# A two-layer hybrid decoder on eight cores: sample keys against states with the states streamed instead of loaded as weights, a third dense PSUM bank, first loads moved, and a new interleaving

### What is the reference?

```python
u = y * (1 + sc_m) + sh_m
proj = einsum('bld,de->ble', u, w_in)            # q, k, v, z, b, a
y, conv_new = causal_conv(qkv, conv0, conv_w)
...
# prompt: chunks of 64 tokens
A = where(strict, einsum('bhncd,bhnsd->bhncs', kb, k) * decay, 0.0)
sol = triangular_solve(A + eye(C), rhs)
def step(S, inp):
    v_new = val - einsum('bhcd,bhde->bhce', kc, S)
    o = einsum('bhcd,bhde->bhce', qd, S) + einsum('bhcs,bhse->bhce', al, v_new)
    S = S * gl[..., None, None] + einsum('bhcd,bhce->bhde', kd, v_new)
# sample: the same rule for one token; needs S0^T k and S0^T q per row and head
...
y = layer_norm(DN_ALPHA * y + ga_m * h, ln_g[i, 0], ln_b[i, 0])
y = layer_norm(DN_ALPHA * y + ga_f * swiglu(u, ffn_w_up[i], ffn_w_down[i]), ln_g[i, 1], ln_b[i, 1])
```

### What was edited?

1. Sample states. The weight is now a small 128x32 tile: for 4 rows at a time GpSimd multiplies the key and query columns of one key head by a 16x16 identity pattern, so that row b's columns stand at place b and the others are zero. The state moves: 128 tiles of 128x256 fp32 (one row, the two value heads of one key head), accumulated over 8 rows in a dense bank, then over both halves of the rows on VectorE into a row tile, and at the end turned by 16 transposes. It was 256 weight loads of 128x128 with 2 columns each.
2. Three dense banks (6, 7, 2) instead of two. The sum of squares is now one dense step of 8 matmuls in a row; its squares go to the `uf` tile.
3. The first block of x is loaded straight into `y` in the setup, ahead of the sample rows and the pooling state, and isn't loaded a second time; the pooling sums leave the setup; two state copies from HBM to HBM move to the end of the samples' work.
4. The decay's exponential: VectorE subtracts the column first, then one 512-wide exponential; it was four of 128 with a bias each.
5. Output and down products are split into two steps each, and all TURNS strings are new.

```diff
+NDB = 3
...
 def dbank(key):
-    return PS[6 + DIDX[key] % 2]
+    return PS[DBANK[DIDX[key] % NDB]]
...
-def sample_ks(it):
-    bb, q4 = it // 4, it % 4
-    w.wait_ge(*V_S.at(0, "q1"))
-    w.wait_ge(d_sk[it % NSK], 16 * (it // NSK + 1))
-    for hh in range(4):
-        c0 = (bb * NH + q4 * 4 + hh) * 2
-        ins = pe.matmul(PS[BANK_LQ][:, c0:c0 + 2], sk_tile(it)[:, hh_(hh)], kqs[:, bb, q4 * 4 + hh, :], start=True, stop=True)
-    ins.then_inc(P_SK.s(it))
+def sample_ks(g, half):
+    pt = dbank(("sk", g))
+    if half == 0:
+        dense_open(("sk", g))
+    w.wait_ge(*G_ZB.at(2 * g + half))
+    kq = kq_tile(half)
+    for i in range(4):
+        it = 8 * g + 4 * half + i
+        w.wait_ge(d_sk[it % NSK], 16 * (it // NSK + 1))
+        ins = pe.matmul(pt[0:32, 0:256], kq[:, i, :, :].rearrange("p t c -> p (t c)"), sk_tile(it), start=(half + i == 0), stop=(half + i == 4))
...
-def square_sum(L, dc):
...
-    pe.matmul(PS[BANK_LQ], one_bf[:], sq_tile(dc), start=(dc == 0), stop=(dc == KC - 1)).then_inc(P_LQ.s(L, dc))
+def square_sum(L):
+    pt = dense_open(("lq", L))
+    for dc in range(KC):
+        w.wait_ge(*A_LSQ.at(L, dc))
+        ins = pe.matmul(pt, one_bf[:], uf[:, dc, :], start=(dc == 0), stop=(dc == KC - 1))
+    done(ins, ("lq", L))
...
 # ScalarE, step P0
-for hh in range(4):
-    nc_ = dec[:, b % 2, 0, n * 16 + 4 * g + hh:n * 16 + 4 * g + hh + 1]
-    ins = act.activation(out=Xt[:, hh_(hh)], in_=Xt[:, hh_(hh)], func=AF.Exp, bias=nc_)
+act.activation(out=Xt, in_=Xt, func=AF.Exp).then_inc(A_DEC.s(u, "DT"))
...
 # VectorE, new step PY
+tt(v4(Xt), v4(Xt), hcol(b % 2, 0, n, g), ALU.subtract).then_inc(V_X.s(u))
...
 # SyncE, setup
-sp.dma_start(out=spool.rearrange("p a b c -> p (a b c)"), in_=spoolT).then_inc(d_set["spool"], 16)
...
+for k in range(KC):
+    sp.dma_start(out=y[:, k, :], in_=x_p[0][:, k * TB:(k + 1) * TB]).then_inc(d_y[k], 16)
 sp.dma_start(out=flat(ys[:]), in_=xs_p).then_inc(d_set["ys"], 16)
+sp.dma_start(out=spool.rearrange("p a b c -> p (a b c)"), in_=spoolT).then_inc(d_set["spool"], 16)
```

More of the change, by code:

```diff
@@ L177, in sequences @@
         steps(kind, range(NUNIT))
-    for kind in ("sm0", "spm", "cg", "su0"):
+    for kind in ("sm0", "spm", "cg", "su0", "st"):
         steps(kind)
-    for kind, n in (("mod", 48), ("ba", NBLK), ("cum", NBLK), ("sr", 4), ("sn1", 4), ("sn2", 4), ("ls", 4 * NBLK), ("lv", 4 * NBLK),
-                    ("sg", 6), ("sk", 64), ("so", 2), ("su", 64)):
+    for kind, n in (("mod", 48), ("ba", NBLK), ("cum", NBLK), ("sr", 4), ("sn1", 4), ("sn2", 4), ("ls", 4 * NBLK), ("lq", 4 * NBLK), ("lv", 4 * NBLK),
+                    ("sg", 6), ("ka", 16), ("sk", 16), ("so", 2), ("su", 64)):
         steps(kind, range(n))
-    for kind in ("xu", "wo", "po", "pm", "yo"):
+    for kind in ("xu", "wa", "wo", "po", "pm", "yo"):
         steps(kind, range(NBLK), range(KC))
@@ L186, in sequences @@
         steps(kind, (SB_TAIL,), range(KC))
-    for kind in ("lq", "lya", "lyb", "lyc"):
+    for kind in ("ns", "lya", "lyb", "lyc"):
         steps(kind, range(4 * NBLK), range(KC))
-    steps("dn", range(2 * NBLK), range(KC))
+    for kind in ("da", "dn"):
+        steps(kind, range(2 * NBLK), range(KC))
     steps("sdn", (2 * SB_TAIL, 2 * SB_TAIL + 1), range(KC))
@@ L214, in orders @@
     order["POOL"] = [("ld", wkeys.index(step[1:])) if step[0] == "ld" else step for step in order["POOL"]]
-    xkeys = [step for step in order["SP"] if step[0] in ("xu", "wo")]
+    xkeys = [step for step in order["SP"] if step[0] == "wo" or step[0] == "xu" and step[1]]
     order["SP"] = [("xl", xkeys.index(step)) if step in xkeys else step for step in order["SP"]]
@@ L226, in dense_of @@
         return [("l2", step[1] * 4 + step[2] * 2 + e) for e in range(2)]
-    if kind in ("mod", "ba", "cum", "pj", "sp", "ug", "uu", "sup", "wo", "dn", "po", "swo", "sdn", "spo", "ls", "su"):
+    if kind in ("mod", "ba", "cum", "pj", "sp", "ug", "uu", "sup", "po", "swo", "sdn", "spo", "ls", "lq", "st", "su"):
         return [step]
+    if kind in ("wa", "da"):
+        return [("wo" if kind == "wa" else "dn", step[1], step[2])]
+    if kind == "ka":
+        return [("sk", step[1])]
     return {"sg": {0: [("sbas",)], 3: [("sprow",), ("sqk2",)], 5: [("sqk",)]}.get(step[-1], []),
@@ L241, in tile_of @@
         return [("in", step[1], step[2] // 2)]
-    if kind == "wo":
+    if kind == "wa":
         return [("out", step[1], step[2])]
@@ L245, in tile_of @@
         return [("up", step[1], step[2])]
-    if kind == "dn":
-        return [("dn", step[1], step[2], 0), ("dn", step[1], step[2], 1)]
+    if kind in ("da", "dn"):
+        return [("dn", step[1], step[2], int(kind == "dn"))]
     if kind == "po" and step[2] == 0:
@@ L389, in sk_tile, with kq_tile @@
     def sk_tile(it):
-        o = 2304 + 512 * (it % NSK)
-        return bigf[:, o:o + 512]
+        o = 2560 + 256 * (it % NSK)
+        return bigf[:, o:o + 256]
+    def kq_tile(i):
+        o = 2304 + 128 * (i % 2)
+        return bigf[:, o:o + 128].rearrange("p (b t c) -> p b t c", b=4, t=2)
     Hflat = H[:].rearrange("p a b -> p (a b)").bitcast(F32)
@@ L517, in build_program @@
     RCS = ev("pe_rc", *RC_STEPS)
-    P_LQ = ev("pe_lq", *range(KC))
-    P_SK = ev("pe_sample_ks")
+    PSK = ev("pe_sample_ks")
     A_SET = ev("act_setup", "nexp", "csil")
@@ L549, in build_program @@
     A_SV = ev("act_sample_tok", "k0", "k1", "v0", "v1", "v2", "v3")
-    V_SET = ev("dve_setup", "lngA", "lnbA", "eps0", "eps1", "idb", "oneb", "cc", "pc", "S", "Sb", "a1", "a2", "a3", "a4", "nexp", "pl0", "pl1", "pl2", "pl3")
+    V_SET = ev("dve_setup", "lngA", "lnbA", "eps0", "eps1", "idb", "oneb", "cc", "pc", "S", "Sb", "a1", "a2", "a3", "a4", "nexp")
+    V_PS = ev("dve_sample_pool_sum", *range(4))
     V_MOD = ev("dve_mod", *range(2))
@@ L558, in build_program @@
     V_QK = ev("dve_qk")
+    V_X = ev("dve_x")
     V_KD = ev("dve_kdec")
@@ L580, in build_program @@
     V_SK = ev("dve_sample_mask")
+    V_SKE = ev("dve_sample_ks")
     V_SU = ev("dve_sample_state", *range(4))
@@ L592, in build_program @@
     G_SUM = ev("pool_lnsum", *range(1, KC))
+    G_ZB = ev("pool_sample_kq")
     G_LY = ev("pool_lny", *range(KC))
@@ L640, in dense_evac @@
             return A_LM.at(key[1])
+        if kind == "lq":
+            return V_LF.at(key[1])
+        if kind == "sk":
+            return V_SKE.at(key[1])
+        if kind == "st":
+            return A_SKE.at(0)
         if kind == "ug":
@@ L668, in dense_evac, with sk_done @@
         return V_SU.at(key[1])
+    def sk_done(i):
+        return dready(("sk", i // 2)) if i % 2 else PSK.at(i // 2)
     def conv_free(w, gi, j):
@@ L723, in dense_open @@
             i = DIDX[key]
-            if i >= 2:
-                w.wait_ge(*dense_evac(DKEYS[i - 2]))
+            if i >= NDB:
+                w.wait_ge(*dense_evac(DKEYS[i - NDB]))
             return dbank(key)
@@ L882, in recur, with out_proj @@
                 pe.matmul(pt, one_bf[:], osq, start=True, stop=True).then_inc(RCS.s(u, "ss"))
-        def out_proj(b, dc):
+        def out_proj(b, dc, half):
             key = ("out", b, dc)
-            pt = dense_open(("wo", b, dc))
-            w.wait_ge(*wready(key))
-            w.wait_ge(*V_ON.at(16 * b + 15))
+            pt = dbank(("wo", b, dc))
+            if half == 0:
+                dense_open(("wo", b, dc))
+                w.wait_ge(*wready(key))
+                w.wait_ge(*V_ON.at(16 * b + 15))
             wt = wtile(key).rearrange("p (k c) -> p k c", k=16)
-            for vc in range(16):
+            for vc in range(8 * half, 8 * half + 8):
                 ins = pe.matmul(pt, wt[:, vc, :], ob[:, ob_at(4 * b + vc // 4, vc % 4), :], start=(vc == 0), stop=(vc == 15))
-            done(ins, ("wo", b, dc))
+            if half:
+                done(ins, ("wo", b, dc))
         def sample_out(b, dc):
@@ L901, in sample_out @@
             done(ins, ("swo", b, dc))
-        def square_sum(L, dc):
-            if dc == 0 and L:
-                w.wait_ge(*V_LF.at(L - 1))
-            if L == 0 and dc == 0:
-                w.wait_ge(*V_S.at(0, "d4"))
-            w.wait_ge(*A_LSQ.at(L, dc))
-            pe.matmul(PS[BANK_LQ], one_bf[:], sq_tile(dc), start=(dc == 0), stop=(dc == KC - 1)).then_inc(P_LQ.s(L, dc))
+        def square_sum(L):
[4 more added lines that the diff above has]
+            done(ins, ("lq", L))
         def channel_sum(L):
@@ L933, in sample_up, with down @@
             done(ins, ("sup", fi, fc))
-        def down(fi, dc):
-            pt = dense_open(("dn", fi, dc))
-            w.wait_ge(*V_HID.at(fi))
-            for half in range(2):
-                key = ("dn", fi, dc, half)
-                w.wait_ge(*wready(key))
-                for j in range(11):
-                    fc = 11 * half + j
-                    ins = pe.matmul(pt, wtile(key)[:, hh_(j)], big[:, fc, :], start=(fc == 0), stop=(fc == FC - 1))
-            done(ins, ("dn", fi, dc))
+        def down(fi, dc, half):
```

(156 more changed lines are left out.)

169 lines of the change are left out of this document (80 added, 89 removed), and 9 rows, old and new, of the table LETTER.

### What does the profiler show before the change?

One profiled execution on the slowest core, in us unless ns is written; L12 is line 12 of the kernel. 1 busy time (PEld: TensorE's weight loads), 2 busy tenths in 40 slices (PEclk: granted clock), 3 DMA queues, 4 the chain that ended last, 5 costly groups with the idle time before them and its releaser, 6 DMA issues.

```text
span 2889.3 us, 53937 instructions; the slowest of 8 cores (2870.9 to 2889.3 us)
## 1 busy us (share of the span) xinstructions
PE 2328.3 (81%) x16890; PEld 1359.7 (47%) x16890; DVE 1614.7 (56%) x2654; ACT 1631.6 (56%) x2798; POOL 1196.2 (41%) x1530
## 2 busy tenths in 40 slices
PE   0677679978985899878966999779957995895997
PEld 0355468844543454534533555444524553443545
DVE  1567756365468647563477536564478533426534
ACT  0577676567476867574466665665568843312311
POOL 1355433353355436532346324543446443314312
PEclk9989777789997999989987999989978997896796
DMA  9677676455761587636542575656734666687696
GB/s 168 107 129 121 105 157 154 107 108 96 125 104 34 91 148 132 132 59 112 93 76 38 90 125 99 135 93 106 121 63 74 114 116 153 139 155 161 151 177 169
DMA packets 124641, 334.90 MB, mean 116 GB/s; under 512 B 14896, under 2 KB 16688, under 8 KB 124208
## 3 DMA queue, kind: packets, MB, share of 16 engines
q0 software_dynamic: 69840, 232.88, 49.7%
q1 hardware_dynamic: 54528, 98.59, 12.8%
HBM read 537.08 MB, written 28.62 MB: 196 GB/s over the span
## 4 chain that ended last, share of the span: by engine, by line
PE 56%; DVE 11%; ACT 10%; issue 9%; DMA 8%; POOL 4%; DVEq 0%; SPq 0%; ACTq 0%; POOLq 0%
PE ps L922 18%; PE ps L943 10%; PE ps L766 8%; POOL y L1747 3%; DMA XR<-x_p 3%; PE ps L1014 2%; DMA ws<-w_inp 2%; DVE big L1342 2%; PE ps L835 2%; PE ps L824 2%; PE ps L891 2%; DVE F L1348 2%; DVE H L1342 2%; DMA ws<-ada_wp 2%; PE ps L1041 2%
## 5 line engine op out<-in xcount | busy, mean ns | idle before, releaser
L922 PE MATMUL ps<-uf,ws 128*128 128x512 bf16 x2816 | 654.1, 384 | 30.6 <-ACT T L1239 11.4
L922 PEld LDWEIGHTS ps<-uf,ws 128*128 128x128 bf16 x2816 | 269.2, 99 | 342.4 <-issue 57.9
L766 PE MATMUL ps<-u,ws 128*128 128x512 bf16 x1536 | 393.4, 407 | 34.0 <-ACT F L1100 22.2
L1342 DVE TENSOR_TENSOR H<-H,ps 128x512 bf16<-128x512 bf16 x384 | 262.5, 684 | 248.4 <-PE ps L835 224.8
L1348 DVE SCALAR_TENSOR_TENSOR F<-F,convw 128x512 f32<-128x512 f32 x384 | 348.1, 906 | 32.6 <-DVE F L1348 0.5
L1169 ACT ACTIVATE H<-ps 128x512 bf16<-128x512 f32 x384 | 226.8, 591 | 165.3 <-PE ps L824 138.1
L943 PE MATMUL ps<-big,ws 128*128 128x512 bf16 x1408 | 312.2, 379 | 4.7 <-DVE big L1342 1.5
L1342 DVE TENSOR_TENSOR big<-T,ps 128x512 bf16<-128x512 f32 x176 | 120.6, 686 | 290.7 <-PE ps L922 258.5
L766 PEld LDWEIGHTS ps<-u,ws 128*128 128x128 bf16 x1536 | 151.9, 103 | 221.4 <-issue 89.6
L1239 ACT ACTIVATE T<-ps 128x512 f32<-128x512 f32 x176 | 105.0, 598 | 256.9 <-PE ps L922 256.3
L1747 POOL TENSOR_TENSOR Pt<-Pt,cst 128x512 f32<-128x512 f32 x128 | 170.0, 1328 | 176.4 <-DVE H L1342 114.6
(11 more groups left out here) (259 smaller groups left out, 4536.5 us busy)
## 6 DMA issues: line engine op xcount, KB each, us to landing
ws<-w_upp POOLq DMA_DIRECT2D x176, 512.0 KB, 7.1
ws<-w_inp POOLq DMA_DIRECT2D x96, 512.0 KB, 8.3
ws<-w_dnp POOLq DMA_DIRECT2D x128, 352.0 KB, 6.3
ws<-ada_wp POOLq DMA_DIRECT2D x48, 512.0 KB, 9.7
XR<-x_p SPq DMA_DIRECT2D x64, 256.0 KB, 5.8
Pt<-crow_d SPq DMA_DIRECT2D x64, 256.0 KB, 5.5
big<-S_in SPq DMA_DIRECT2D x64, 256.0 KB, 4.2
ws<-w_outp POOLq DMA_DIRECT2D x32, 512.0 KB, 7.2
```

Source lines behind the costliest of these rows:

```text
L766: ins = pe.matmul(pt, wt[:, k, hh_(step % 2)], u_t[:, k, :], start=(k == 0), stop=(k == KC - 1))
L922: ins = pe.matmul(pt, wt[:, k, hh_(0 if kind == "ug" else 1)], uf[:, k, :], start=(k == 0), stop=(k == KC - 1))
L1342: return v.tensor_tensor(out=out, in0=in0, in1=in1, op=op)
```

### What were the times without the change?

| what | value |
|---|---|
| median of three runs | 2890.7 us |
| the profiled execution's own time | 2890.79 us |
| span of its slowest core | 2889.3 us |
| PE busy | 2328.3 us (81%) |
| DVE, ACT, POOL busy | 1614.7, 1631.6, 1196.2 us |
| chain that ended last | PE 56%, DVE 11%, ACT 10%, issue 9%, DMA 8%, POOL 4% |

### What happened to the run time?

Change in run time: -2.5%.

The changed kernel takes 2820.35 us (median of 4 runs, 2811.39 to 2829.87) against 2892.73 us for the kernel before (4 runs): the ratio is 0.9749, with a 95% interval of 0.9704 to 0.9794, so 2.5% faster. That lies in the forecast range and 26 us under the forecast time.

What follows compares the result with a forecast made beforehand. The prediction took TensorE to bound the kernel, busy 2328 of 2889 us. Its sum was 2891 us less 5 (states), 8 (start) and 32 (rest), about 2846 us, with 2790 to 2900 us as range.

Steps and rivals of the forecast that it cites:

- The term for the sample states: Stage of the sample states: dearer streams and a faster clock for the other work cancel or leave some 5 us gain.
- The rival: Streams cost their full 27 us, stage clock stays 0.72, new order gives nothing: 2912 us; chance of slower 0.11.
- The term for the start: Kernel start: pooling state no longer precedes the first work, x is read once; 6 to 10 us gained.
- The term for the rest: Behind the start: third bank, finer steps, shorter exponential, new interleaving remove perhaps a tenth of roughly 400 us idle: 30 to 40 us.

### Why was the prediction right, and which terms were wrong?

**The main cause.** The 72 us come from two things together: the new order with its third dense bank, and the streaming of the sample states. Alone the first gave 32 us, and the second 4 us, which can't be told from none. With the states streamed and the new start, but the old order, two banks and four short exponentials kept, the kernel took 2883.1 us, ratio 0.9985 to the kernel before (0.9964 to 1.0007). With the third bank added it took 2858.7 us. With the new order as well it takes 2820.35 us. And with the new order and three banks but the states as weights it took 2855.6 us. So the order and the bank are worth 63 us where the states are streamed (bank 24, order 38) and 32 us where they aren't; streaming is worth 35 us in the new order and 4 in the old. By the ratios to the kernel before, since the runs were not all taken on one chip, it is 68 us (bank 31, order 37), 32, 40 and 4.

**How streaming saves.** The products themselves weren't made cheaper: at the full granted clock eight pairs of row and head take 1.90 us of TensorE as weights and 1.89 us as streams. But over the stage in which fp32 states are loaded as weights the granted clock is low: 0.72 in the kernel before and 0.61 in the new order with weights, against 0.97 with streams, and 0.98 with streams in the old order. In the new order streaming took 34 us from the products (96.7 to 62.3 us busy) and 15 us from everything else between them (58.5 to 43.5). The levels are 2.4 and 1.2 GHz: one and the same run shows sixteen records in 1.90 us and in 3.54 us. TensorE wasn't idle ahead of a fall: in one from the full clock to 0.53 it had been busy for all of the 3 us before it. It was 97% busy in that stage (155.2 of 160 us) and 99% in the kernel before (160.3 of 162 us). The Trainium skill, "TensorE: Matmul & The Clock Gate", section "Part 1: The HAM clock gate", has the same two levels, and lets a block that watches how busy TensorE has recently been choose between them. The trace agrees on the levels; on the choice, what the profile calls busy didn't decide it, since the busier stage had the lower clock.

**The term for the sample states (a gain of 5 us) was mis-sized.** It took one step of four states, eight records in 0.86 us, and multiplied it by 64 to 55 us. That step stood at the full clock. In the same trace other steps of eight records take 1.81 us, and the products of the whole stage are 84.1 us busy. The stage's own busy time would have shown it. The other work of the stage was therefore 76 us and not 105. The price of the streams, put at up to 82 us, was 62.3: at the full clock a product takes 0.47 us and not 0.64, half of one with 512 columns. The forecast did count a gain of the other work from a clock near 0.9, 21 us, which in the new order came as 15, but set it against a loss that didn't exist. Measured in the new order: 35 us where 5 were forecast.

**The rival was refuted in each part.** By it the kernel would end near 2912 us: the streams 27 us dearer, the clock of the stage at 0.72 and the new order without effect. The streams took 22 us less than the weights had in the kernel before (62.3 for 84.1), the clock was 0.97, and the order with the bank gave 32 us even without streaming.

**The term for the start (6 to 10 us) rested on a wrong reading, and no gain from it can be seen.** It said that the first block of x is read once and that the pooling state is moved out of the way. The x isn't read once: 8 transfers go to `y` and 56 to `XR`, 64 as before. With all transfers at the start put back, TensorE idled 60.9 us for 40.5 ahead of the modulation's products, and the kernel took 2814.8 us, ratio 0.9775 (0.9735 to 0.9815) where the changed kernel has 0.9749. That interval holds no difference and also the forecast 6 to 10 us. In the two traces the first projection begins 17 us earlier after the change (69.3 for 86.2 us) and the first block's projections end only 5 us earlier (369.8 for 375.2). That the delta rule, on several engines, sets the pace in between is argued and not shown.

**The term for the rest (30 to 40 us) had the right mechanism and missed how it works with the streams.** It counted on a third dense bank, finer steps, a shorter exponential and a new interleaving. Waits did go: ahead of the up products 30.6 became 10.5 us, ahead of the two delta-rule groups 166.8 together became 130.4. Without the streams they gave 32 us, inside the term; beside the streams 63. The term was a tenth of roughly 400 us of idle time behind the start; the trace has 496 us there (561 less the 65 of the first 72 us), so the 32 us match by a share that was guessed. What it missed is that freed TensorE time is lost again in an order that doesn't use it: in the old order with streams the products took 24 us less of TensorE, and it idled 22.6 us more in the stage and 22 us more ahead of the two largest delta-rule groups over the whole kernel. Of the 24 us only 7 reached the end of that execution, and 4 the median.

**The exponential was named as one of the sources and gave nothing that can be told.** With the four short exponentials of the decay back and VectorE's step left out, the kernel took 2814.8 us, ratio 0.9760 (0.9741 to 0.9780). The forecast also said that VectorE's extra step would cost nothing; the run shows only that the two together are even.

The time fell in the range because two terms that were too small (the states and the order) outweighed one of which nothing is seen (the start): 72 us measured, 45 forecast. What the new order without its third bank would take wasn't tried, nor what the third bank gives in the old order with the states as weights; how much of the 38 us belongs to the finer steps of the output and down products, and how much to the rest of the order, is open too.

### What carries over to other kernels?

Price a group of small products by its busy time over its whole stage, at the clock of that stage, and not by one burst, which may stand at either level of the clock. A stage that is full of work at a low granted clock can be shortened by changing what is loaded and what moves, even where the products cost the same at full clock, since all that is interleaved with them speeds up as well. And when TensorE is made faster inside a fixed order of steps, expect the gain to turn into waits for the other engines until the order is made anew; measure the two together and apart.

### What was not expected of the hardware?

- The granted clock fell to 0.61 to 0.72 in a stage in which TensorE was 97 to 99% busy by the profile, with fp32 weight loads for every product; it was 0.97 with 256 fp32 columns moving past 32-column weights, at 89% busy (105.8 of 119 us). All eight cores show these clocks (0.61 to 0.75 with the weight loads, 0.93 to 0.99 with the moving states).
- Moving 32 columns past each 128x128 fp32 weight instead of 2 costs nothing that can be seen at the same clock: sixteen records take 1.92 us for 1.90 at the full clock and 3.56 for 3.52 at half. The clock of the stage was a little higher, 0.68 for 0.61.
- At full clock, an fp32 product of two columns takes about 0.24 us and one of 256 columns about 0.47 us (eight in 1.90 us, four in 1.89 us). As 32 columns cost what two cost, it is likely the weight load that is paid there. The Trainium skill, "TensorE: Matmul & The Clock Gate", section "LDWEIGHTS (loading the stationary operand)", has the load grow with the weight's columns. The trace agrees in direction: a 32-column fp32 load has a median of 110 ns, a 128-column one in the kernel before 192 ns, 1.7 times as long for four times the columns.
- In the new order with streams TensorE came to wait for the states' transfers: 7.6 us after the change, 10.8 us in the run with the start put back, whose stage took 131 us for 119 and whose profiled execution took 2828.7 us for its median of 2814.8.
